# One subtraction per weight chunk in place of two, in a two-layer diffusion backbone

**Profiler page.** The page is one execution under the profiler, slowest core; times in us unless marked ns, Lnnn a source line. Parts: engine busy times, 40 slices in busy tenths (PEclk is TensorE's granted clock), DMA queues, the critical chain, the costliest instruction groups (busy, mean ns, idle before and its releaser), DMA issues.

```text
span 2867.0 us, 41390 instructions
## 1 busy us (share of the span) xinstructions
PE 2797.7 (98%) x16875; PEld 2311.5 (81%) x16875; DVE 1951.3 (68%) x2857; ACT 1413.4 (49%) x2168; POOL 72.0 (3%) x85
## 2 busy tenths in 40 slices
PE   6999999999999999999999999999999999999998
PEld 3777787767777778778888888888888888888887
DVE  3677464567778778777677777867566566566665
ACT  3555353543343333334657777786454444444444
POOL 0000000000000000000000011110000000000000
PEclk8999999999999999999999999999999999999999
DMA  8998857798998888896367776765555565565653
GB/s 323 361 346 276 304 205 276 258 337 304 322 322 311 310 307 320 304 320 212 120 233 232 229 224 207 226 209 172 192 162 184 187 188 191 188 194 185 183 190 118
DMA packets 379308, 697.71 MB, mean 243 GB/s; under 512 B 12224, under 2 KB 55648, under 8 KB 378352
## 3 DMA queue, kind: packets, MB, share of 16 engines
q1 hardware_dynamic: 374432, 678.47, 69.5%
q0 software_dynamic: 4080, 14.37, 1.6%
q10 hardware_dynamic: 608, 2.23, 0.2%
HBM read 686.50 MB, written 8.52 MB: 242 GB/s over the span
## 4 chain that ended last, share of the span: by engine, by line
PE 88%; DMA 5%; DVE 4%; ACT 2%; issue 1%; ACTq 0%; SPq 0%; DVEq 0%
PE bank L1547 53%; PE bank L1546 13%; PE bank L1549 13%; PE bank L1606 4%; DMA raw<-in_mlp_w 3%; DMA raw<-in_mod_w 1%; DVE w_lo L988 1%; PE bank L1885 1%; ACT w_hi L603 1%; PE bank L1589 1%; DVE acc L1009 1%; ACT SQ L709 1%; PE bank L1623 0%; PE bank L1903 0%; DMA x_tok<-in_x_sample 0%
## 5 line engine op out<-in xcount | busy, mean ns | idle before, releaser
L988 DVE TENSOR_TENSOR w_lo<-raw,w_hi 128x1024 fp32r<-128x1024 f32 x860 | 1022.2, 1220 | 672.6 <-ACT w_hi L603 672.1
L1547 PE MATMUL bank<-HL,w_hi 128*128 128x512 f32 x4272 | 1388.3, 400 | 16.7 <-DVE U L1128 5.6
L603 ACT ACTIVATE w_hi<-raw 128x1024 fp32r<-128x1024 f32 x860 | 871.8, 1048 | 942.2 <-PE bank L1547 524.6
L1547 PE MATMUL bank<-HID,w_hi 128*128 128x512 f32 x2560 | 821.5, 398 | 2.0 <-DVE U L1128 1.9
L1547 PEld LDWEIGHTS bank<-HL,w_hi 128*128 128x128 f32 x4272 | 665.6, 189 | 90.8 <-issue 86.6
L1546 PE MATMUL bank<-HL,w_lo 128*128 128x256 f32 x2136 | 595.8, 279 | 0.0
L1549 PE MATMUL bank<-HL,w_lo 128*128 128x256 f32 x2136 | 594.2, 278 | 0.0
L1546 PEld LDWEIGHTS bank<-HL,w_lo 128*128 128x128 f32 x2136 | 402.0, 188 | 97.8
L1549 PEld LDWEIGHTS bank<-HL,w_lo 128*128 128x128 f32 x2136 | 403.0, 189 | 85.0
L1547 PEld LDWEIGHTS bank<-HID,w_hi 128*128 128x128 f32 x2560 | 395.3, 189 | 38.1 <-issue 36.8
L1546 PE MATMUL bank<-HID,w_lo 128*128 128x256 f32 x1280 | 356.4, 278 | 0.0
(11 more groups left out here) (240 smaller groups left out, 1478.3 us busy)
## 6 DMA issues: line engine op xcount, KB each, us to landing
raw<-in_mlp_w SPq DMA_DIRECT2D x256, 1024.0 KB, 5.5
raw<-in_mod_w SPq DMA_DIRECT2D x156, 1024.0 KB, 7.0
raw<-in_ssm_w_in SPq DMA_DIRECT2D x80, 1024.0 KB, 5.4
raw<-in_na_wqkv SPq DMA_DIRECT2D x48, 1024.0 KB, 7.5
raw_d<-in_mod_w SPq DMA_DIRECT2D x36, 1024.0 KB, 9.6
raw<-in_ssm_w_out SPq DMA_DIRECT2D x32, 1024.0 KB, 5.0
raw<-in_na_wo SPq DMA_DIRECT2D x16, 1024.0 KB, 7.3
bc_prompt<-ac_scratch SPq DMA_DIRECT2D x16, 512.0 KB, 8.3
```

The lines of the kernel that those rows point to most:

```text
L603: nc.scalar.activation(HI[place_of[k]][:, u * n:(u + 1) * n], raw[:, T % RAW_SLOTS, u * n:(u + 1) * n], ACT.Copy).then_inc(hi_ready, 1)
L988: nc.vector.tensor_tensor(LO[place_of[k]][:, s], raw[:, T % RAW_SLOTS, s], HI[place_of[k]][:, s], ALU.subtract).then_inc(lo_ready, 1)
L1547: i = nc.tensor.matmul(bank[b][:, :], hi, a, start=first, stop=last)
```

**Starting point.**

| what | value |
|---|---|
| time, median of 3 runs (range) | 2866.48 us (2866.42 to 2867.05) |
| span of the profiled execution | 2867.0 us |
| PE (TensorE matmul) busy | 2797.7 us, 98% |
| DVE (VectorE) busy | 1951.3 us, 68% |
| ACT (ScalarE) busy | 1413.4 us, 49% |
| subtractions of 128x1024 into `w_lo` | 860, 1022.2 us busy, 1220 ns each |
| idle time of VectorE just before them | 672.6 us, of it 672.1 for ScalarE's `w_hi` |

**Computes.**

```python
hp = modulate(rms_norm(xp, norm_mlp[i]), mp[3], mp[4])
hs = modulate(rms_norm(xs, norm_mlp[i]), ms[3], ms[4])
xp = xp + mp[5] * (jnp.square(jax.nn.relu(hp @ mlp_w1[i])) @ mlp_w2[i])
xs = xs + ms[5] * (jnp.square(jax.nn.relu(hs @ mlp_w1[i])) @ mlp_w2[i])
```

**Patch.** A chunk's low part is made by one subtraction over both halves, which waits for both halves of `w_hi` and adds 2 to `lo_ready` at its end. First groups behind the norms, and all groups of phase kind "q" with `rep == 0`, keep the two halves.

```diff
                 p, rep, c = where[T]
                 n, k = CH_KT // 2 * p.wid(rep), nth[T]
-                for u in range(2):
+                whole = not (rep == 0 and (p.name in AFTER_NORM or p.kind == "q"))
+                for u in (1,) if whole else range(2):
                     dve.wait_ge(hi_ready, 2 * k + u + 1)
-                    s = slice(u * n, (u + 1) * n)
+                    s = slice(0 if whole else u * n, (u + 1) * n)
                     nc.vector.tensor_tensor(LO[place_of[k]][:, s], raw[:, T % RAW_SLOTS, s], HI[place_of[k]][:, s],
-                                            ALU.subtract).then_inc(lo_ready, 1)
+                                            ALU.subtract).then_inc(lo_ready, 2 if whole else 1)
```

**Estimate beforehand.** The prediction took TensorE to bound the kernel wherever the change acts. Losses of about 3.5 us in layer 1, 4 in layer 0 and 3 in the scan, about 10 in sum, gave 2877 us (2866 to 2893, 8 times in 10).

**Effect.** New time over old: 1.014, so slower.

| | before | after |
|---|---|---|
| time, median (range) | 2866.45 us (2866.32 to 2867.05) | 2906.59 us (2906.06 to 2907.85) |
| ratio, 95% interval | | 1.014 (1.0127 to 1.0152) |
| span of the profiled execution | 2867.0 us | 2906.1 us |
| VectorE busy | 1951.3 us | 1905.3 us |
| VectorE idle just before the subtractions, waiting for `w_hi` | 672.1 us | 817.2 us |

The changed kernel lost 40.1 us, although VectorE has 46.0 us less to do. The page of the changed kernel, part 5 (count | busy us, mean ns | idle before, what ended it), shows both sides. The subtraction is one line further down in the changed file, at L989.

The account below looks back on a forecast made before the run.

Parts of the forecast that it names:

- Nothing to gain: Stretches from 560 us on: TensorE is the limit, low-part waits are 4.7 us, so the change gives it almost nothing.
- The saving per chunk: VectorE's subtraction: one of 2048 elements takes some 2.3 us against 2.36 for a pair, saving about 0.07 us off the path.
- The boundary from an up to a down phase in layer 1: Low half announced late at the up-to-down change: a stall of 0.7 to 1.0 us, four times, about 3.5 us.
- Layer 0's MLP at 4 us: Layer 0's groups, activation before every second chunk, modulation pieces between: strips give margin, loss estimated at 4 us.
- The scan at 3 us: Scan stretch, VectorE busy 444 and ScalarE 420 of 600 us: some of 84 chunks lose a little, estimated 3 us.

**Why the prediction was right about the direction and too small by a factor of four.**

The forecast was 2877 us (2866 to 2893), 10 us more than before; the kernel took 2906.59 us, 40.1 us more.

**The main cause.** The subtraction makes the low part of a weight chunk from the raw chunk and `w_hi`, which ScalarE rounds in two halves. One subtraction for both halves does two things, and both delay TensorE. It starts only when ScalarE has rounded the second half, about 1 us after it could have begun, and VectorE works in order, so everything behind it, above all the evacuation of the PSUM banks, slips by as much. With that late start alone (two short subtractions that both wait for the second half) the kernel took 2894.77 us, 29.0 us more than the 2865.74 us of the kernel before on the same chip. And the first half of the low part is announced to TensorE only with the second. With that late word alone (two short subtractions that start as early as before, the first of which tells nobody) the kernel took 2879.34 us, 13.6 us more. The larger part is the late start.

**Nothing to gain: right.** The forecast said that TensorE bounds the kernel and waits only 4.7 us for the low part, so a quicker VectorE gives it almost nothing. In the changed kernel VectorE was busy 46.0 us less and the time grew. With the merge kept to the scan from its eighth group on, the output product and layer 1's MLP, and the halves kept for the chunk behind the activation where a down product or the output product begins, VectorE was busy 29.9 us less and the time was unchanged (ratio 1.0002, 0.9992 to 1.0011).

**The saving per chunk: right for the pair in a row.** It was put at 0.07 us, from 2.36 us for a pair to some 2.3 us; the long subtraction took 2.29 us. A lone short one takes 1.22 us, so 1024 more elements cost 1.07 us and the fixed part is 0.15 us; a pair in a row hides half of it. Over the whole kernel 423 merges saved 46.0 us, 0.11 us each, since many pairs were not in a row. The Trainium skill's page "VectorE: DVE Perf Modes", section "The TRN2 errata — SBUF-src ops pay a fixed extra latency per instruction", gives 2291 ns for an fp32 addition of two tensors of 2048 elements, and this trace agrees, with 2293 ns as the median. That section of the Trainium skill also says that one large tile pays a fixed cost once and small ones pay it each time, and advises tiles of 512 elements or more, which both kernels here have; the runs show that going from 1024 to 2048 gains nothing where VectorE is not the limit, and loses where the larger tile has to wait for its last input.

**The boundary from an up to a down phase in layer 1: right.** The forecast was a stall of 0.7 to 1.0 us, four times, 3.5 us. Measured were four steps of 1.06 us, just above the upper edge, and 4.6 us over the stage. With late start alone this stage lost 0.0 us, with late word alone 5.1: here it is the word, because both halves of `w_hi` were ready when VectorE came to them.

**Layer 0's MLP at 4 us: wrong, this is the step that failed most.** The stage lost 20.1 us. The forecast looked at when the low part would be ready for TensorE, and let the strips (TensorE's products with modulation weights, which stand between the weight chunks) supply the margin. It did not follow VectorE's queue behind the subtraction. There stand the pieces of the modulation sum and the evacuation of the banks, and the strips gave no room: at the group's end near 1228 us of the kernel before they took 1.0 us, and the first bank was evacuated at 1228.13, 0.22 us ahead of the product that needs it. In this stage TensorE's waits for `U` grew from 7.5 to 15.9 us, and those for the low part, which the strips were to cover, from 0.3 to 7.6 us. Late start alone gives 13.3 us of the stage, late word 6.0.

**The q stage: left out of the sum.** The forecast looked only at the stretches from 560 us on, though all groups of the q stage but the first are merged. The stage lost 10.7 us with the v product behind it, and 9.6 us with late start alone. In its last four groups, which have no strips between them, the subtraction, the finish, the copy of the next banks and the next rounding form a loop over ScalarE and VectorE. One turn of it went from 5.81 to 6.72 us, where TensorE needs about 5.58 us for the 32 products of a chunk (an estimate from 3330 products in 580 us of layer 1's MLP). That TensorE was busy for nearly all of the stage (343.74 us of the 350 from 50 us on) hid that it had no margin there.

**The scan at 3 us, taken from the busy shares: wrong the other way.** Over the forecast's stretch, 1480 to 2080 us, the changed kernel lost nothing (-0.1 us), though the two engines together are at their busiest there (VectorE 444 and ScalarE 420 of 600 us). The loss in the mixer sits in its first groups and the norm before them, 4.4 us from 1400 to 1480.

**The loads: at most a small share.** A merged or late subtraction also frees the raw chunk's buffer later, so the next load could start later. But TensorE's waits for the modulation weights were 10.3 us before and 10.6 after, and ScalarE's idle time that is put down to loads just before its roundings was 417.8 us before, 424.2 in the changed kernel and 408.9 with late start alone, which lost 29.0 us all the same. Placed beside the same TensorE instructions, the 256 roundings in layer 0's MLP start on the median 0.00 us later than before, and 95% of them no more than 0.23 us later. In layer 1's MLP, with late start alone, three quarters of the loads are issued at least 0.9 us later, and the stage lost 0.0 us. A test in which only the buffers come free late was not run, so a small share of it stays possible.

**What to carry to other kernels.**

When two instructions of an in-order engine are merged, the merged one starts at its last input and speaks at its last output: price not the fixed cost that is saved, but the delay of everything that stands behind it in the queue, at every place where that engine hands over a buffer. An engine with a third of its time idle (VectorE was busy 68% of the span) can still have no slack at a handover; look for the chain from its input to the next engine's wait, stage by stage, not at the busy share. Here the halves that let three engines overlap were worth more than the overhead of one instruction; where a merge is wanted, it can be kept to the stages whose handovers have room.

**What was not expected of the hardware.**

A busy TensorE told nothing of its margin. In layer 1's MLP of the kernel before it was busy 580.00 of 580 us, and the view shows no wait for the low part at the four boundaries from the up to the down product. Yet when the low part was told of 1.07 us later (2.29 us for the long subtraction less 1.22 for the first short one), each boundary lost 1.06 us: there had been no margin to speak of, and no wait in the view either.
